# Stick-breaking attention: a quarter of the remainder subtraction goes to GpSimd, and the output accumulator alternates between two PSUM banks

## The chip, the cores and the metric

The kernel runs on one core of a Trainium2 chip. The metric is the device time of one execution in microseconds (us); the kernel before takes 3079.29 us, the median of three runs (3078.33 to 3082.39).

The engines are TensorE (PE, with its weight loads as PEld), VectorE (DVE), ScalarE (ACT), GpSimd (POOL) and SyncE (SP). Each runs its own list of instructions strictly in order and waits on semaphores that the other engines count up.

## What is computed

The program is two networks in a row: a block with differential and neighbourhood attention and a mixture of experts, and then two hybrid layers with retention and stick-breaking attention. Only the stick-breaking attention is changed. It runs once in each of the two hybrid layers, with 8 heads of width 64 over 1024 positions:

```python
z = jnp.einsum('bhqd,bhsd->bhqs', qi, k) * scale
log_beta = jax.nn.log_sigmoid(z)
log_keep = jnp.where(mask, jax.nn.log_sigmoid(-z), 0.0)
suffix = lax.cumsum(log_keep, axis=3, reverse=True) - log_keep
a = jnp.where(mask, jnp.exp(log_beta + suffix), 0.0)
return jnp.einsum('bhqs,bhse->bhqe', a, v)
```

The mask is strictly causal. The result is gated, joined with the retention's output and projected.

## The kernel before

`stick_breaking_phase` (from L2938) handles two heads at a time, stacked on the axis that the code calls `a`. There are four head pairs. For each pair it takes the queries in two halves of 512 columns, the later half (`half` = 1) first, and inside a half it goes over blocks `s` of 128 keys from the last to the first. One such step is a **unit**; a pair has 12 units, a layer 48. I number the units of a pair by **place**, 0 to 11. Causality cuts the columns on the diagonal: places 0 to 11 work on 128, 256, 384, 512, 512, 512, 512, 512, 128, 256, 384 and 512 columns per head, so on twice that many for both heads in one instruction.

A unit n passes these steps, each named after its function:

- `score` (PE, L3047): the score z in PSUM, in three matmuls per head on operands split into a rounded part and its remainder; on the diagonal also a mask.
- `copy_z` (ACT, L3123): z to SBUF. `cap` (DVE, L3187): minimum of z and 40 into the buffer `soft`.
- `exp` and `log` (ACT, L3129 and L3135): in place in `soft`. `soften` (DVE, L3192): maximum of z and that.
- The result is split into a rounded part `hi` and a remainder `lo` for TensorE: `hi` of head 0 by DVE at the end of `soften` (L3196), `hi` of head 1 by ACT in `high` (L3142), and `lo` of both heads by DVE in `split` (L3201), one subtraction of `hi` from `soft`.
- `add_up` (PE, L3061 and L3065): running sums over keys in the PSUM tile `psT`. `carry` (PE, L3075) adds the rest of the block, after `weigh` has read the sums.
- `weigh` (DVE, L3208): z minus the sums. `weights` (ACT, L3147): exponential of that.
- `multiply` (PE, L3088): weights times values, accumulated over a half in the PSUM bank `psO`. After the last unit of a half `gate_o` (DVE, L3215) multiplies the accumulator by the gate. The next half's first `multiply` waits for that.

The order on each engine is written out by hand, in one loop over n. PE: `add_up(n)`, `multiply(n-1)`, sometimes a `turn` (L3033, transposes for the next pair), `score(n+4)`, `carry(n)`. ACT: `exp(n+2)`, `log(n+2)`, `copy_z(n+3)`, `weights(n)`, `high(n+2)`, sometimes a `take` (L3115). DVE:

```python
weigh(n)
if n + LEAD < N:
    soften(n + LEAD)
cap(n + LEAD + 1)
if n + LEAD < N:
    split(n + LEAD)
if n > 0 and last(n - 1):
    gate_o(halves_before(n) - 1, n - 1)
if misc(n) is not None:
    lower(*misc(n), psM)
```

`LEAD` is 2. `turn`, `take` and `lower` (DVE, L3179) bring in the next pair's queries and keys in the PSUM bank `psM`, at places 3 to 6 of the first three pairs. GpSimd has no work in this phase. `soft` has two buffers, `hi` and `lo` three.

Of the kernel before, what the change touches and what calls it, by code (L numbers as in the profile page):

```python
# [5 lines left out]
F = mybir.dt.float32  # L6
# [4 lines left out]
ALU = mybir.AluOpType  # L11
# [2922 lines left out]
HS, DS = 8, 64  # L2934
# [3 lines left out]
def stick_breaking_phase(nc, k, tag, layer, proj, y, after):  # L2938
# [3 lines left out]
    UNITS = [(pair, half, s) for pair in range(HS // 2) for half in (1, 0) for s in range(4 * half + 3, -1, -1)]  # L2942
    N = len(UNITS)
    PER = N // (HS // 2)
    with ExitStack() as stack:
        s_ = Scope(nc, tag, stack)
        raw, v, con = k.stick_raw, k.stick_v, k.stick_con
        q_hi, q_lo, k_hi, k_lo = ([s_.sb(f"{n}{p}", [P, SEQ], R) for p in range(2)] for n in ("q_hi", "q_lo", "k_hi", "k_lo"))
        ZB, SPLIT_B, LEAD = 4, 3, 2
        z = [s_.sb(f"z{p}", [P, 2, CH]) for p in range(ZB)]  # L2950
        soft, w = ([s_.sb(f"{n}{p}", [P, 2, CH]) for p in range(2)] for n in ("soft", "w"))
# [1 line left out]
        mask_r, upto_r, past_r, ident_r = (s_.sb(n, [P, P], R) for n in ("mask_r", "upto_r", "past_r", "ident_r"))  # L2953
        psZ = [k.ps[:, 2 * p:2 * p + 2, :] for p in range(2)]
        psT = k.ps[:, 4:6, :]
        psO = k.ps[:, 6, :]
        psM = k.ps[:, 7, :]

        loaded = s_.sems("loaded", 2)
        con_done, turned, taken, lowered, scored, copied, capped, exped, logged, softed = (s_.sem(n) for n in (  # L2960
            "con_done", "turned", "taken", "lowered", "scored", "copied", "capped", "exped", "logged", "softed"))
        hi0_done, hi1_done, lo_done, summed, carried, weighed, w_done, product, o_taken = (s_.sem(n) for n in (
            "hi0_done", "hi1_done", "lo_done", "summed", "carried", "weighed", "w_done", "product", "o_taken"))
        block = s_.block()

        def part(ap):
# [6 lines left out]
        def cols(n):  # L2973
            return slice(off(n), CH)

        def first(n):
            return UNITS[n][2] == 4 * UNITS[n][1] + 3
# [4 lines left out]
        def halves_before(n):  # L2982

            return sum(last(m) for m in range(n))
# [5 lines left out]
        def misc(n):  # L2990


            pair, place = n // PER, n % PER
            if place in (3, 4, 5, 6) and pair + 1 < HS // 2:
                return pair + 1, place - 3
            return None

        def turns_before(n):
            return 4 + sum(misc(m) is not None for m in range(n))

        def wait_split_free(engine, n):

            if last(n):
                engine.wait_ge(summed, n + 1)
            else:
                engine.wait_ge(carried, carries_upto(n))

        @block.sync
        def _(sp):
            def load(pair):  # L3010
                for i in (1, 0):
                    first_col = S0 + i * SB + pair * 2 * DS
                    sp.dma_start(raw[i][:], part(proj[:, first_col:first_col + 2 * DS])).then_inc(loaded[i], 16)

            sp.wait_ge(turned, 4)
            load(1)
            load_early(sp, k, *after)
            sp.wait_ge(k.ret_stored, 16 * (layer + 1))
            load_rows_ahead(sp, k, y, DM - SB)
            for pair in range(2, HS // 2):  # L3020
                sp.wait_ge(turned, 4 * pair)
                load(pair)

        @block.tensor
        def _(pe):
            def turn(pair, group, bank):
                i, b = (1 - group // 2), 1 - group % 2
                if pair == 0:
                    pe.wait_ge(k.stick_loaded[i], 16 * (layer + 1))
                else:  # L3030
                    pe.wait_ge(loaded[i], 16 * pair)
                for t in range(4):
                    end = pe.transpose(bank[:, t * P:(t + 1) * P], raw[i][:, 4 * b + t, :], k.ident[:])  # L3033
                end.then_inc(turned, 1)

            def score(n):
                pair, half, s = UNITS[n]
                p = pair % 2
                pe.wait_ge(lowered, 4 * (pair + 1))
                if n >= 2:  # L3040
                    pe.wait_ge(copied, n - 1)
                qs, ks = slice(CH * half + off(n), CH * (half + 1)), slice(s * P, (s + 1) * P)
                diagonal = s >= 4 * half
                for i, (kk, qq) in enumerate(((k_hi, q_hi), (k_lo, q_hi), (k_hi, q_lo))):
                    for a in range(2):
                        head = slice(a * DS, (a + 1) * DS)
                        end = pe.matmul(psZ[n % 2][:, a, cols(n)], kk[p][head, ks], qq[p][head, qs],  # L3047
                                        start=(i == 0), stop=(i == 2 and not diagonal))
                if n == 0:
                    pe.wait_ge(con_done, 4)  # L3050
                if diagonal:
                    for a in range(2):
                        end = pe.matmul(psZ[n % 2][:, a, off(n):off(n) + P], ident_r[:], mask_r[:], start=False, stop=True)
                end.then_inc(scored, 1)

            def add_up(n):
                if first(n) and n > 0:
                    pe.wait_ge(weighed, n)
                for a in range(2):
                    pe.wait_ge((hi0_done, hi1_done)[a], n + 1)  # L3060
                    pe.matmul(psT[:, a, cols(n)], upto_r[:], hi[n % SPLIT_B][:, a, cols(n)], start=first(n), stop=False,  # L3061
                              skip_group_check=True)
                pe.wait_ge(lo_done, n + 1)
                for a in range(2):
                    end = pe.matmul(psT[:, a, cols(n)], upto_r[:], lo[n % SPLIT_B][:, a, cols(n)], start=False, stop=True,  # L3065
                                    skip_group_check=True)
                end.then_inc(summed, 1)

            def carry(n):
                if last(n):  # L3070
                    return
                pe.wait_ge(weighed, n + 1)
                for i, part_ in enumerate((hi, lo)):
                    for a in range(2):
                        end = pe.matmul(psT[:, a, cols(n)], past_r[:], part_[n % SPLIT_B][:, a, cols(n)], start=False, stop=(i == 1),  # L3075
                                        skip_group_check=True)
                end.then_inc(carried, 1)

            def multiply(n):
                pair, half, s = UNITS[n]  # L3080
                pe.wait_ge(w_done, n + 1)
                if n == 0:
                    pe.wait_ge(k.stick_v_loaded, 16 * (layer + 1))
                if first(n) and n > 0:
                    pe.wait_ge(o_taken, halves_before(n))
                for a in range(2):
                    ch = (2 * pair + a) * DS
                    end = pe.matmul(psO[a * DS:(a + 1) * DS, cols(n)], v[:, s, ch:ch + DS], w[n % 2][:, a, cols(n)],  # L3088
                                    start=first(n), stop=last(n), skip_group_check=True)
                end.then_inc(product, 1)  # L3090

            for group in range(4):
                turn(0, group, psZ[group // 2][:, group % 2, :])
            for n in range(LEAD + 2):
                score(n)
            for n in range(N):
                add_up(n)
                if n > 0:
                    multiply(n - 1)
                if misc(n) is not None:  # L3100
                    pe.wait_ge(lowered, turns_before(n))
                    turn(*misc(n), psM)
                if n + LEAD + 2 < N:
                    score(n + LEAD + 2)
                carry(n)
            multiply(N - 1)

        @block.scalar
        def _(act):
# [51 lines left out]
            for n in range(N):  # L3161
# [5 lines left out]
                if misc(n) is not None:  # L3167
                    take(*misc(n), psM)

        @block.vector  # L3170
        def _(dve):
            def lower(pair, group, bank):
# [9 lines left out]
            def cap(n):  # L3182
                if n < N:
                    dve.wait_ge(copied, n + 1)
                    if n >= 2:
                        dve.wait_ge(hi1_done, n - 1)
                    dve.tensor_scalar(soft[n % 2][:, :, cols(n)], z[n % ZB][:, :, cols(n)], Z_TOP, None, ALU.min).then_inc(capped, 1)  # L3187

            def soften(n):
# [7 lines left out]

            def split(n):
                dve.wait_ge(hi0_done, n + 1)
                dve.wait_ge(hi1_done, n + 1)  # L3200
                dve.tensor_tensor(lo[n % SPLIT_B][:, :, cols(n)], soft[n % 2][:, :, cols(n)], hi[n % SPLIT_B][:, :, cols(n)].bitcast(F),  # L3201
                                  ALU.subtract).then_inc(lo_done, 1)

            def weigh(n):
                dve.wait_ge(summed, n + 1)
# [4 lines left out]
            def gate_o(i, n):  # L3210

                pair, half = i // 2, 1 - i % 2
                dve.wait_ge(product, n + 1)
                own = k.gT[:, pair, half * CH:(half + 1) * CH]
                dve.tensor_tensor(own, psO, own, ALU.mult).then_inc(o_taken, 1)  # L3215

            for group in range(4):
                lower(0, group, psZ[group // 2][:, group % 2, :])
# [192 lines left out]
```

## Time and profile before

| | |
|---|---|
| median of three runs | 3079.29 us |
| the profiled execution's own time | 3080.26 us |
| span of its profile | 3078.7 us |
| busy in the span: PE / PEld / DVE / ACT / POOL | 91% / 71% / 56% / 40% / 10% |
| first layer's stick-breaking, 2038 to 2256 us | PE 188.6, DVE 185.2, ACT 179.8, POOL 0 us busy of 218 |
| second layer's, 2750 to 2972 us | PE 182.8, DVE 187.5, ACT 182.7, POOL 0 us busy of 222 |

The shares of the whole span average over phases of different nature: in the expert phase, for example, VectorE waits for TensorE. What matters here is the two stretches of about 220 us each in the lower rows, in which three engines are each busy for 82 to 86% of the time.

### The profile page before, as it was taken

Reading aid. Unit: us, or ns where it says so; the run is one execution under the profiler, and the core shown is the slowest. Engines: PE = TensorE matmul, PEld = TensorE weight load, DVE = VectorE, ACT = ScalarE, POOL = GpSimd, SP = SyncE. Lnnn points to the kernel's source line nnn. Section 1 sums busy time; section 2 is a strip of 40 time slices with the busy share of each in tenths; the row PEclk is TensorE's granted clock in tenths of the full one; section 3 lists DMA queues with packets and bytes.
Section 4 is the critical chain, followed back from the end, with each engine's and each line's share of the span. In section 5 each row is a group of like instructions: output and inputs, shape, how many; then the busy total and the mean of one; then the engine's idle time right before and its main releaser. Section 6 shows DMA issues by size and latency. Waiting matters only on the chain. (4 is left out here: it accounts for less than half of the span.)

```text
span 3078.7 us, 60657 instructions
## 1 busy us (share of the span) xinstructions
PE 2786.8 (91%) x24014; PEld 2192.2 (71%) x24014; DVE 1739.2 (56%) x3280; ACT 1243.8 (40%) x2040; POOL 310.0 (10%) x468
## 2 busy tenths in 40 slices
PE   7999897999869999999698999878888999968878
PEld 6787565777648888877486888755567888765557
DVE  4762787775151222222255677478955667559874
ACT  4332565785130100000164322268832322248861
POOL 0000564000032222222100000000000000000000
PEclk9999898999989999999799999989889999989999
DMA  5222764212369999999764133541044223270024
GB/s 181 93 75 68 240 197 137 76 50 84 127 251 337 381 381 383 380 385 379 274 205 135 55 110 114 163 122 28 1 148 160 69 90 112 87 220 15 15 86 140
DMA packets 226425, 504.77 MB, mean 164 GB/s; under 512 B 30337, under 2 KB 102849, under 8 KB 201537
## 3 DMA queue, kind: packets, MB, share of 16 engines
q1 hardware_dynamic: 202448, 448.57, 40.7%
q0 software_dynamic: 22640, 53.42, 6.4%
q8 instruction: 122, 2.00, 0.3%
q14 instruction: 63, 0.51, 0.1%
q10 hardware_dynamic: 1152, 0.27, 0.0%
HBM read 414.04 MB, written 93.66 MB: 165 GB/s over the span
## 5 line engine op out<-in xcount | busy, mean ns | idle before, releaser
L1975 PE MATMUL ps<-w_up,ex_xT 128*32 128x128 f32 x3072 | 347.0, 274 | 0.0
L1973 PE MATMUL ps<-w_up,ex_xT 128*32 128x384 f32 x3072 | 342.8, 490 | 4.4 <-DMA w_up<-in_w_dram 3.3
L1975 PEld LDWEIGHTS ps<-w_up,ex_xT 128*32 128x32 f32 x3072 | 332.6, 110 | 0.6
L1913 DVE TENSOR_TENSOR ex_hid<-ps,ex_act 32x128 f32<-32x128 f32 x96 | 28.2, 294 | 287.0 <-PE ps L1975 286.2
L927 ACT CAST next_w<-early 128x512 fp32r<-128x512 f32 x128 | 79.5, 621 | 256.7 <-PE ps L1245 219.5
L2000 PE MATMUL ps<-w_down,ex_hT 128*32 128x512 f32 (+1 forms) x1536 | 177.0, 494 | 4.1 <-DMA w_down<-in_w_dram 3.9
L2002 PE MATMUL ps<-w_down,ex_hT 128*32 128x256 f32 x768 | 177.0, 385 | 0.0
L1029 DVE TENSOR_TENSOR next_w<-early,next_w 128x512 fp32r<-128x512 f32 x128 | 88.3, 691 | 134.5 <-ACT next_w L927 133.7
L694 PE MATMUL ps<-mix_in_wh,mix_in_xh 128*128 128x512 f32 x384 | 152.4, 397 | 7.3 <-DVE mix_in_xl L474 3.7
L695 PE MATMUL ps<-mix_in_wl,mix_in_xh 128*128 128x512 f32 x384 | 150.7, 392 | 0.0
L696 PE MATMUL ps<-mix_in_wh,mix_in_xl 128*128 128x512 f32 x384 | 150.4, 392 | 0.0
L298 POOL DMA_DIRECT2D x<-y x12 | 6.4, 538 | 1272.7 <-PE ps L674 1272.7
L1922 DVE COPY ex_y<-ps 32x256 f32<-32x256 f32 x93 | 39.7, 427 | 160.0 <-PE ps L2002 159.2
L1973 PEld LDWEIGHTS ps<-w_up,ex_xT 128*32 128x32 f32 x3072 | 120.1, 110 | 12.3 <-DMA w_up<-in_w_dram 7.6
L3088 PE MATMUL ps<-stick_w,stick_v 128*64 128x512 f32 (+3 forms) x384 | 91.1, 556 | 38.3 <-DVE gT L3215 35.8
L2643 DVE CUSTOM_DVE_ANT_0 na_sc<-ps,na_bias 128x512 f32<-128x512 f32 x128 | 83.0, 686 | 51.8 <-ACT na_e L2613 29.2
L1243 PE MATMUL ps<-next_w,in_sh 128*128 128x512 f32 x288 | 112.0, 389 | 0.0
L1244 PE MATMUL ps<-next_w,in_sh 128*128 128x512 f32 x288 | 112.0, 389 | 0.0
L1245 PE MATMUL ps<-next_w,in_sl 128*128 128x512 f32 x288 | 112.0, 389 | 0.0
L3192 DVE TENSOR_TENSOR stick_soft<-stick_z,stick_soft 128x256 f32<-128x256 f32 (+2 forms) x96 | 91.7, 955 | 21.2 <-ACT stick_soft L3135 19.9
L1243 PE MATMUL ps<-next_w,next_x 128*128 128x512 f32 x256 | 102.5, 400 | 0.0
L1871 ACT COPY ex_xT<-ps 128x768 f32<-128x768 f32 x33 | 26.3, 798 | 188.3 <-PE ps L1954 188.3
(521 smaller groups left out, 7404.7 us busy)
## 6 DMA issues: line engine op xcount, KB each, us to landing
w_up<-in_w_dram SPq DMA_DIRECT2D x128, 1024.0 KB, 14.3
w_down<-in_w_dram SPq DMA_DIRECT2D x64, 1024.0 KB, 14.8
proj<-in_st SPq DMA_DIRECT2D x104, 256.0 KB, 2.1
da_w_ada<-in_w_ada_dram SPq DMA_DIRECT2D x32, 768.0 KB, 4.9
in_right<-in_w_in_dram SPq DMA_DIRECT2D x16, 1024.0 KB, 5.9
early<-in_w_in_dram SPq DMA_DIRECT2D x14, 1024.0 KB, 6.0
x<-proj SPq DMA_DIRECT2D x24, 512.0 KB, 6.7
proj<-mix_in_out SPq DMA_DIRECT2D x40, 256.0 KB, 2.0
```

What stands on the lines that cost most here:

```text
L694: pe.matmul(o, xh[:, kt, tok], wb[0], start=(kt == 0), stop=False)
L695: pe.matmul(o, xh[:, kt, tok], wb[1], start=False, stop=False)
L696: last = pe.matmul(o, xl[:, kt, tok], wb[0], start=False, stop=(kt == KT - 1))
L1243: pe.matmul(o, h[:, j, cols], wh[:, n % RING, :], start=first, stop=False, skip_group_check=n >= PLAIN)
L1244: pe.matmul(o, h[:, j, cols], wl[:, n % RING, :], start=False, stop=False, skip_group_check=n >= PLAIN)
L1245: return pe.matmul(o, l[:, j, cols], wh[:, n % RING, :], start=False, stop=end, skip_group_check=n >= PLAIN)
L1973: pe.matmul(o[group(g), :], tokens[g], wh[j][:, q, 0:HM], start=first, stop=end)
L1975: last = pe.matmul(o[BR:P, g * HQ:(g + 1) * HQ], tokens[g], wh[j][:, q, HM:], start=first and g == 0, stop=end, skip_group_check=True)
L2000: pe.matmul(psY[group(g), cols], hT[:, q, group(g)], wy[j][:, i, cols], start=first, stop=end)
L2002: last = pe.matmul(psY[BR:P, g * YQ:(g + 1) * YQ], hT[:, q, group(g)], wy[j][:, i, YM:], start=first and g != 1, stop=end, skip_group_chec ...
L3088: end = pe.matmul(psO[a * DS:(a + 1) * DS, cols(n)], v[:, s, ch:ch + DS], w[n % 2][:, a, cols(n)], start=first(n), stop=last(n), skip_grou ...
L3192: dve.tensor_tensor(ap, z[n % ZB][:, :, cols(n)], ap, ALU.max).then_inc(softed, 1)
```

## The change

```diff
-        psO = k.ps[:, 6, :]
+        psO = [k.ps[:, 7 - half, :] for half in range(2)]
...
-                pe.wait_ge(lo_done, n + 1)
                 for a in range(2):
+                    pe.wait_ge((lo0_done, lo1_done)[a], n + 1)
                     end = pe.matmul(psT[:, a, cols(n)], upto_r[:], lo[n % SPLIT_B][:, a, cols(n)], start=False, stop=True,
...
-                if first(n) and n > 0:
-                    pe.wait_ge(o_taken, halves_before(n))
+                if first(n) and halves_before(n) > 1:
+                    pe.wait_ge(o_taken, halves_before(n) - 1)
+                if first(n) and half == 0:
+                    pe.wait_ge(lowered, turns_before(n))
...
                     pe.wait_ge(lowered, turns_before(n))
+                    if misc(n)[0] > 1 and misc(n)[1] == 0:
+                        pe.wait_ge(o_taken, 2 * UNITS[n][0])
                     turn(*misc(n), psM)
...
+        @block.gpsimd
+        def _(pool):
+            for n in range(N):
+                pool.wait_ge(hi1_done, n + 1)
+                if n >= SPLIT_B:
+                    wait_split_free(pool, n - SPLIT_B)
+                pool.tensor_tensor(lo[n % SPLIT_B][:, 1, cols(n)], soft[n % 2][:, 1, cols(n)], hi[n % SPLIT_B][:, 1, cols(n)].bitcast(F),
+                                   ALU.subtract).then_inc(lo1_done, 1)
...
                         dve.wait_ge(hi1_done, n - 1)
+                        dve.wait_ge(lo1_done, n - 1)
...
             def split(n):
                 dve.wait_ge(hi0_done, n + 1)
-                dve.wait_ge(hi1_done, n + 1)
-                dve.tensor_tensor(lo[n % SPLIT_B][:, :, cols(n)], soft[n % 2][:, :, cols(n)], hi[n % SPLIT_B][:, :, cols(n)].bitcast(F),
-                                  ALU.subtract).then_inc(lo_done, 1)
+                dve.tensor_tensor(lo[n % SPLIT_B][:, 0, cols(n)], soft[n % 2][:, 0, cols(n)], hi[n % SPLIT_B][:, 0, cols(n)].bitcast(F),
+                                  ALU.subtract).then_inc(lo0_done, 1)
...
-                dve.tensor_tensor(own, psO, own, ALU.mult).then_inc(o_taken, 1)
+                dve.tensor_tensor(own, psO[half], own, ALU.mult).then_inc(o_taken, 1)
```

`split` on VectorE now does head 0 alone and waits only for `hi` of head 0, which VectorE itself makes. The subtraction of head 1 is GpSimd's, released by `high` on ScalarE. The two halves of a pair accumulate in bank 6 and bank 7 in turn, so the first `multiply` of a half waits for the `gate_o` of the half before the last one. Bank 7 is also `psM`; two waits keep `turn` and `multiply` apart there.

On VectorE, this is the order before, in the middle of the first pair (the row that ends in `stick_k_lo` or `stick_q_lo` is a `lower`, the one with `stick_lo` the `split`):

```order
L3187 TENSOR_SCALAR stick_soft<-stick_z 128x1024
L3201 TENSOR_TENSOR stick_lo<-stick_soft,stick_hi 128x1024
L3179 SCALAR_TENSOR_TENSOR stick_k_lo<-ps,stick_k_hi 128x512
L3208 TENSOR_TENSOR stick_w<-stick_z,ps 128x1024
L3192 TENSOR_TENSOR stick_soft<-stick_z,stick_soft 128x1024
L3196 CAST stick_hi<-stick_soft 128x512
```

And with the change, at the same place:

```order
L3201 TENSOR_SCALAR stick_soft<-stick_z 128x1024
L3214 TENSOR_TENSOR stick_lo<-stick_soft,stick_hi 128x512
L3192 SCALAR_TENSOR_TENSOR stick_k_lo<-ps,stick_k_hi 128x512
L3221 TENSOR_TENSOR stick_w<-stick_z,ps 128x1024
L3206 TENSOR_TENSOR stick_soft<-stick_z,stick_soft 128x1024
L3210 CAST stick_hi<-stick_soft 128x512
```

The order is the same and the `split` is half as wide. On GpSimd, which had no instruction in the phase, stand 48 new ones in each layer; this is a piece of them, from one pair into its second half:

```order
L3180 TENSOR_TENSOR stick_lo<-stick_soft,stick_hi 128x128
L3180 TENSOR_TENSOR stick_lo<-stick_soft,stick_hi 128x256
L3180 TENSOR_TENSOR stick_lo<-stick_soft,stick_hi 128x384
L3180 TENSOR_TENSOR stick_lo<-stick_soft,stick_hi 128x512 x5
L3180 TENSOR_TENSOR stick_lo<-stick_soft,stick_hi 128x128
```

One instruction per unit has moved, with both of its inputs and its output in SBUF. The order on TensorE and ScalarE is unchanged.

## Rows read from the trace of the kernel before

**Rows 1.** Busy time per stretch, two pairs; columns: stretch, us, engines, PEclk, DMA, GB/s.

```profile
2102.26:2153.72 51.46, 45.19 (x242) 27.77 (x240) 46.16 (x68) 44.55 (x65) 0.00 (x0) 0.90 0.08 21
2870.90:2922.30 51.40, 44.83 (x242) 27.79 (x240) 46.24 (x67) 44.54 (x65) 0.00 (x0) 0.90 0.00 1
```

**Rows 2.** Waits of the first of them, 2102.3 to 2153.7; total, times, longest.

```profile
PE ps L3088 <- DVE gT L3215: 5.0, 2, 2.5
ACT stick_w L3147 <- DVE stick_w L3208: 4.0, 5, 1.4
DVE stick_w L3208 <- PE ps L3065: 1.9, 2, 1.2
ACT stick_soft L3129 <- DVE stick_soft L3187: 1.7, 4, 0.4
DVE stick_soft L3192 <- ACT stick_soft L3135: 1.3, 2, 0.7
DVE stick_lo L3201 <- ACT stick_hi L3142: 0.7, 2, 0.5
```

**Rows 3.** Groups by line and form, VectorE's split, 2038 to 2256 us.

```profile
L3201 DVE TENSOR_TENSOR stick_lo<-stick_soft,stick_hi 128x1024 fp32r<-128x1024 f32 x24 | 29.3, 1223 | 1.6 <-ACT stick_hi L3142 0.3
L3201 DVE TENSOR_TENSOR stick_lo<-stick_soft,stick_hi 128x768 fp32r<-128x768 f32 x8 | 7.6, 951 | 0.0
L3201 DVE TENSOR_TENSOR stick_lo<-stick_soft,stick_hi 128x512 fp32r<-128x512 f32 x8 | 5.5, 691 | 0.6
```

**Rows 4.** Timeline around the split of place 4; columns: start, us, engine, line.

```profile
2113.78 0.62 ACT L3142 CAST stick_hi<-stick_soft 128x512 fp32r<-128x512 f32 x1 [0.16 <-DVE stick_soft L3192]
2113.78 0.43 DVE L3196 CAST stick_hi<-stick_soft 128x512 fp32r<-128x512 f32 x1
2114.13 0.69 DVE L3187 TENSOR_SCALAR stick_soft<-stick_z 128x1024 f32<-128x1024 f32 x1
2114.73 1.22 DVE L3201 TENSOR_TENSOR stick_lo<-stick_soft,stick_hi 128x1024 fp32r<-128x1024 f32 x1
```

**Rows 5.** Timeline around the split of place 5.

```profile
2118.63 0.69 DVE L3187 TENSOR_SCALAR stick_soft<-stick_z 128x1024 f32<-128x1024 f32 x1
2118.76 0.61 ACT L3142 CAST stick_hi<-stick_soft 128x512 fp32r<-128x512 f32 x1
2119.47 1.23 DVE L3201 TENSOR_TENSOR stick_lo<-stick_soft,stick_hi 128x1024 fp32r<-128x1024 f32 x1
```

**Rows 6.** Timeline in the first block's attention, GpSimd beside VectorE.

```profile
470.81 2.12 DVE L2332 SCALAR_TENSOR_TENSOR da_w<-da_e,da_coef 128x1024 f32<-128x1024 f32 x1
470.84 1.00 POOL L2157 TENSOR_TENSOR da_m_gained<-da_m_gained,da_m_norm 128x384 f32<-128x384 f32 x1
476.57 1.28 DVE L2332 SCALAR_TENSOR_TENSOR da_w<-da_e,da_coef 128x1024 f32<-128x1024 f32 x1
477.01 1.71 POOL L2157 TENSOR_TENSOR da_m_gained<-da_m_gained,da_m_norm 128x384 f32<-128x384 f32 x1
477.85 1.03 DVE L2346 TENSOR_TENSOR da_junk<-early 128x128 f32<-128x128 f32 x1
```

**Rows 7.** The same two VectorE lines over the kernel; ns min/median/max.

```profile
L2346 DVE TENSOR_TENSOR da_junk<-early x32: 266/278/1027, 333.7 to 515.0; 128x128 f32<-128x128 f32 x32
L2332 DVE SCALAR_TENSOR_TENSOR da_w<-da_e,da_coef x32: 1283/1285/2119, 317.8 to 508.8; 128x1024 f32<-128x1024 f32 x32
```

**Rows 8.** GpSimd's two-input instructions elsewhere, groups by line.

```profile
L2507 POOL TENSOR_TENSOR early<-early,att_rs 128x512 f32<-128x512 f32 x8 | 8.1, 1037 | 0.0
L1722 POOL TENSOR_TENSOR ex_idx_own<-ex_idx,ex_nothing 96x2 int32<-96x2 int32 x33 | 6.1, 186 | 206.8 <-PE ps L1954 205.0 <-DMA ex_idx<-slot_rows 1.8
```

**Rows 9.** Timeline after the gate of a half: places 1 and 2.

```profile
2106.69 0.68 DVE L3208 TENSOR_TENSOR stick_w<-stick_z,ps 128x512 f32<-128x512 f32 x1
2107.52 1.23 DVE L3192 TENSOR_TENSOR stick_soft<-stick_z,stick_soft 128x1024 f32<-128x1024 f32 x1
2111.66 0.95 DVE L3208 TENSOR_TENSOR stick_w<-stick_z,ps 128x768 f32<-128x768 f32 x1 [0.72 <-PE ps L3065]
```

More of the change, by code:

```diff
@@ L2961, in stick_breaking_phase @@
             "con_done", "turned", "taken", "lowered", "scored", "copied", "capped", "exped", "logged", "softed"))
-        hi0_done, hi1_done, lo_done, summed, carried, weighed, w_done, product, o_taken = (s_.sem(n) for n in (
-            "hi0_done", "hi1_done", "lo_done", "summed", "carried", "weighed", "w_done", "product", "o_taken"))
+        hi0_done, hi1_done, lo0_done, lo1_done, summed, carried, weighed, w_done, product, o_taken = (s_.sem(n) for n in (
+            "hi0_done", "hi1_done", "lo0_done", "lo1_done", "summed", "carried", "weighed", "w_done", "product", "o_taken"))
         block = s_.block()
@@ L3083, in multiply @@
                     pe.wait_ge(k.stick_v_loaded, 16 * (layer + 1))
-                if first(n) and n > 0:
-                    pe.wait_ge(o_taken, halves_before(n))
+                if first(n) and halves_before(n) > 1:
+                    pe.wait_ge(o_taken, halves_before(n) - 1)
+                if first(n) and half == 0:
+                    pe.wait_ge(lowered, turns_before(n))
                 for a in range(2):
                     ch = (2 * pair + a) * DS
-                    end = pe.matmul(psO[a * DS:(a + 1) * DS, cols(n)], v[:, s, ch:ch + DS], w[n % 2][:, a, cols(n)],
+                    end = pe.matmul(psO[half][a * DS:(a + 1) * DS, cols(n)], v[:, s, ch:ch + DS], w[n % 2][:, a, cols(n)],
                                     start=first(n), stop=last(n), skip_group_check=True)
```

## Prediction
> **What bounds the kernel now.** I read first the busy time by stretch. A head pair of the stick-breaking phase takes 51.46 us, and another one, in the other layer, the same to within 0.1 us [rows 1]; there are eight, so each 0.1 us per pair is worth 0.8 us of the whole. Inside a pair VectorE is busy for 46.2, PE for 45 and ScalarE for 44.6 us. No engine can be relieved of much before the next one binds: an ideal pair would still take ScalarE's 44.6 us. The table of waits is to be read second, for who is late. ScalarE waits for VectorE for 4.0 and 1.7 us per pair; VectorE waits for PE 1.9, for ScalarE's `log` 1.3 and for its `high` 0.7; PE waits 5.0 us for `gate_o`, twice 2.5 [rows 2]. VectorE is thus idle for only some 4 us of 51 and is what the others wait for: it sets the pace, most of all on the units of full width at places 3 to 5, where its list runs without a gap. Shortening its list is the right place to look. What decides is whether the work that leaves it really leaves it. For that I read, third, GpSimd's few two-input instructions in other phases of the same trace, and what VectorE did beside them.
>
> **What leaves VectorE.** A `split` of 1024 elements takes 1.223 us, of 768 0.951, of 512 0.691 [rows 3]: 0.133 us less for each 128. Halved, a full unit saves 0.53, the 384-column unit 0.40, the 256-column unit 0.27 and the 128-column unit 0.13. A pair has 6 full units and 2 of each other kind: 3.18 + 0.80 + 0.54 + 0.26 = **4.78 us per pair**. Not all of it counts. Behind the splits of 128 and 256 columns VectorE next waits for something that it doesn't itself delay: the `log` of the 384-column unit (1.3 us per pair, two waits [rows 2]), a `take`, or the sums of PE. I count those four splits, 0.80 us, as worth nothing, and 3.98 us remain.
>
> **What the new instruction costs.** Rows of GpSimd with two full inputs show 1.00 us for 384 elements [rows 6] and 0.186 for 2 [rows 8], so 2.13 ns per element and, on that line, 1.27 us for 512 columns. The lower bound is the 1.04 us of a 512-wide row whose second input is one number per 128 elements [rows 8]; the upper, in proportion to width, 1.33. I take 1.27, since the new instruction has two full inputs.
>
> It does not run beside VectorE freely. In the first block a two-input VectorE instruction that takes 0.278 us as a rule took 1.03 us beside GpSimd, and one of 1.285 us took 2.12 [rows 6, 7]; and GpSimd's instruction that takes 1.00 us took 1.71 when it met a VectorE instruction already running. In each case one stood still until the other was through. In detail: GpSimd at 477.01 finished at 478.72, so its 1.00 us began at 477.72, which is 0.13 before the row of VectorE's 476.57 + 1.28 = 477.85 ends; VectorE's 0.278 us finished at 478.88, so began at 478.60, 0.12 before GpSimd's row ends; in the other case (2.12 against 1.285, GpSimd's end at 471.84) 0.19 before. I take 0.15.
>
> Which comes first in the changed kernel? GpSimd is released by `high`, VectorE goes on with `cap` and then `split`. At place 4 `high` ends at 2114.40, `cap` at 2114.82, and `split` starts 0.09 before that end [rows 4]. A waiting engine starts about 0.1 us after its release (`high` ends at 2119.37 and `split` starts at 2119.47 [rows 5]). So GpSimd asks at 2114.50, during `cap`, and `split` asks at 2114.73. GpSimd is first in line, gets its turn 0.13 before the end of `cap`, and VectorE loses, counted from `split`'s old start, -0.13 + 0.09 + 1.27 - 0.15 = **1.08 us**: twice the 0.53 that it saved. For 384 columns it is 1.00 - 0.19 = 0.81 against 0.40. That `cap`, with one input, holds GpSimd off at all no row shows. If it doesn't, GpSimd starts at its request, some 0.2 us earlier, and each block is 0.2 us shorter; I keep that as a bound and take the case with the waiting, because every row in which the two met shows waiting. The Trainium skill (SBUF — State Buffer, section "Who interferes with whom") says that the two engines share a port pair that is held for a whole instruction, and that a copy or a tensor-scalar instruction in a two-port mode holds it as a two-input one does. By this `cap` does hold GpSimd off; without it the sum below would be 6 x 0.2 = 1.2 us per pair less, 3071 us. The rows on two-input instructions agree with it; for `cap` no run here shows it.
>
> Of a pair's units, places 2, 3, 4, 6 and 10 look like place 4 in the timeline: `high` is over about 0.3 us before the old `split`. In the other seven `high` ended after or with `cap`, as at place 5 [rows 5]; there `split`, which no longer waits for `high`, starts before GpSimd asks, and GpSimd runs beside `lower` and `weigh`, which read PSUM and one SBUF tensor. Place 5 I move to the first group: once the blocks before it make VectorE later, `weights` waits for `weigh`, and `high` then follows `soften` at once and ends inside `cap`, as at place 4. At places 7 and 11 the `cap` between is only 256 wide and over in time. So four full and two 384-column units are blocked: 4 x 1.08 + 2 x 0.81 = **5.94 us per pair**.
>
> **What waits go.** The gate's wait: `multiply` no longer holds PE for 2.5 us twice per pair. VectorE's 0.72 us wait for PE at place 2 [rows 9] is its consequence and goes; the other wait for PE, 1.2 us at place 11, follows a chain through `carry` and `add_up` that starts from `weigh` and stays. Most of PE's 5.0 us is therefore worth nothing: `weigh` of the next unit stands behind `gate_o` on VectorE anyway. With the 0.08 us by which instructions on VectorE normally overlap, 0.80 us go. `split`'s waits for `high` at full units, seen as gaps of 0.1 us where 0.09 of overlap was normal, go at places 5, 7 and 11: about 0.2 each, 0.6. VectorE's gap before `soften` at place 3 (2106.69 + 0.68 to 2107.52, with the lost overlap 0.23 [rows 9]) and its twin in the other half swallow 0.46 of the blocks. Together 1.86.
>
> **What is added at no cost.** `cap` now also waits for GpSimd's remainder of two units earlier: GpSimd ends at the latest 1.3 us into the next round, and `cap` stands behind `weigh` and `soften` there, 2.4 us on full units; on the shortest GpSimd may hold `soften` for 0.2 us, ahead of a wait for PE. `add_up` needs the remainder most of a round after it is asked for. The two waits for `lowered` and `o_taken` on bank 7 come three places after what they wait for. If these covers were gone, it would be GpSimd's own 1.27 us. The 96 more waits on PE fall into its idle 6 us per pair.
>
> **Sum.** 5.94 - 3.98 - 1.86 = +0.1 us per pair, 0.8 us in all, on the profiled execution's 3080.26, so 3081; the median of the runs is 1.0 lower. I forecast **no change, 3080 us**. With 1.04 instead of 1.27 us it would be 4 x 0.23 = 0.9 less per pair, 3073; with 1.33, 4 x 0.06 more, 3082. My places carry an error of about one block either way, 1 us per pair, 8 us. This case's own range is 3068 to 3092. The Trainium skill (GPSIMD Engine Reference, section "Elementwise — side-by-side cycle accounting") puts such an instruction at 1.96 times VectorE's time: an estimate of 1.35 us from VectorE's 0.691, and a sum of about 3083.
>
> **Rival 1: GpSimd comes second everywhere.** If VectorE's back-to-back instructions keep their turn, or ScalarE stays just late enough that `split` is always asked first, no block falls on VectorE. Then 3.98 + 0.80 + 0.6 = 5.4 us leave its list per pair. Then ScalarE binds, and the pair can shorten by no more than ScalarE waits for VectorE. Its waits for `weigh`, 4.0 us per pair [rows 2], can go; those for `cap`, 1.7, stay, since `cap` follows ScalarE's own `copy_z`. Between half of the 4.0 and all of it I take 3 us per pair: 3080 - 24 = **3056**. For it: once ScalarE binds, `high` comes after `weights` and thus late, so the state feeds itself. Against: at place 4 GpSimd's request leads by 0.23 us.
>
> **Rival 2, slower: GpSimd comes first everywhere.** The blocked state feeds itself too: a later VectorE makes ScalarE wait for `weigh`, and then `high` follows `soften` at once. If that reaches places 7 and 11 and the narrow units, the blocks are 2 x 1.08 more, 2 x 0.54 (256 columns, 0.73 us) and 2 x 0.27 (128, 0.46 us): 3.8 us, of which the 0.8 of savings that counted for nothing swallow part. That is +3.0 per pair: 3080 + 24 = **3104**. It turns slower than the noise with a seventh blocked unit, if that is a full one: 1.08 x 8 = 9 us. Against: with a `cap` of 256 elements `split` is asked some 0.2 us before GpSimd.
>
> **How the numbers follow.** 0.2%, about 6 us, is what a measurement can tell from no change. I give the forecast 0.55, rival 1 0.27, rival 2 0.18. Of the forecast's case a quarter lies below 3073, half within, a quarter above 3085. Faster: 0.55 x 0.25 + 0.27 = 0.40; same: 0.30; slower: 0.14 + 0.16 = 0.30. The range 3054 to 3098 takes in nearly all of the first case, most of rival 1 and the nearer edge of rival 2.
>
> **What would show it.** GpSimd rows of 1.27 us (or 1.04), and longer where it waited; `split` rows on VectorE of 1.6 to 1.8 us instead of 0.69 at places 2, 3, 4, 5, 6 and 10, and 0.69 at the others; no wait of `multiply` for `gT`; a pair of 51.5 us. All `split` rows at 0.69 would be rival 1, nearly all long rival 2. The forecast is wrong if the pair moves by over 0.8 us.

## Result, and the profile after

The changed kernel takes **3089.77 us** (median of 20 runs, 3084.30 to 3094.69), the kernel before 3080.45 us (20 runs, 3074.26 to 3084.61). The ratio is **1.0032, 95% interval 1.0026 to 1.0038**: slower by 0.3%, about 9 us. That is inside the range of the prediction, but its likeliest case was no change, so its sum is wrong by about 9 us. All busy times below come from the profiled executions: the span before is 3078.7 us, after 3089.9.

Two pairs after, the busy time by stretch, in the columns of [rows 1]:

```profile
2101.67:2154.90 53.23, 45.30 (x242) 27.70 (x240) 46.51 (x68) 45.05 (x65) 14.22 (x13) 0.90 0.07 20
2154.90:2206.98 52.08, 44.19 (x242) 26.96 (x240) 46.58 (x67) 45.12 (x65) 14.19 (x13) 0.93 0.00 1
```

VectorE (the third engine, 46.5 us) is as busy as before although half of every `split` (half, not the quarter that the title says) has gone to GpSimd (the fifth, 14.2 us): what left its list came back as waiting inside its rows. The groups by line and form, 2038 to 2259 us, which answer to [rows 3], show where:

```profile
L3214 DVE TENSOR_TENSOR stick_lo<-stick_soft,stick_hi 128x512 fp32r<-128x512 f32 x24 | 33.8, 1410 | 0.0
L3214 DVE TENSOR_TENSOR stick_lo<-stick_soft,stick_hi 128x384 fp32r<-128x384 f32 x8 | 10.9, 1366 | 0.0
L3214 DVE TENSOR_TENSOR stick_lo<-stick_soft,stick_hi 128x256 fp32r<-128x256 f32 x8 | 3.9, 484 | 0.0
```

An instruction of 128x512, 0.691 us before [rows 3], takes 1.410 on average, and more than the 1.223 of the twice as wide one. Of the eight 256-column ones one is long. The timeline at place 4, to be read beside [rows 4], shows one block (other engines' lines left out):

```profile
2113.57 0.62 ACT L3146 CAST stick_hi<-stick_soft 128x512 fp32r<-128x512 f32 x1
...
2113.92 0.69 DVE L3201 TENSOR_SCALAR stick_soft<-stick_z 128x1024 f32<-128x1024 f32 x1
2114.27 1.47 POOL L3180 TENSOR_TENSOR stick_lo<-stick_soft,stick_hi 128x512 fp32r<-128x512 f32 x1 [3.28 <-ACT stick_hi L3146]
...
2114.52 1.77 DVE L3214 TENSOR_TENSOR stick_lo<-stick_soft,stick_hi 128x512 fp32r<-128x512 f32 x1
```

`high` on ScalarE ends at 2114.19, GpSimd starts 0.08 later, while VectorE is in `cap`; `split` follows at 2114.52 and ends at 2116.29, 0.55 after GpSimd's end at 2115.74. Less its own 0.69 it began work at 2115.60.

The waits of the first of these two pairs, 2101.67 to 2154.90, answer to [rows 2] (total, times, longest):

```profile
PE ps L3075 <- DVE stick_w L3221: 5.7, 3, 1.9
ACT stick_w L3151 <- DVE stick_w L3221: 5.2, 6, 2.3
DVE stick_w L3221 <- PE ps L3065: 3.4, 3, 2.8
DVE stick_soft L3206 <- ACT stick_soft L3139: 2.2, 2, 1.1
```

PE no longer waits 5.0 us for `gate_o`; it waits 5.7 for `weigh` before `carry`, a wait that is not among PE's in the same pair before. ScalarE waits longer for `weigh` (5.2 against 4.0), and VectorE longer for PE's sums (3.4 against 1.9).

To see where in a pair the time goes, I took the start of every `weigh` from the timeline: the time from one to the next is the round of a place. Means over the eight pairs (for place 11 over the six that another pair follows), added up in groups of rounds, in us. A `split` in the round of a place belongs to the unit two places later, so the six blocks fall into the rounds 0 to 4 and 8:

| rounds | before | forecast change | after | measured change |
|---|---|---|---|---|
| 0 and 1 | 9.14 | -0.07 | 9.62 | +0.48 |
| 2 to 4 | 14.44 | +1.45 | 15.69 | +1.25 |
| 5 and 6 | 8.42 | -0.73 | 8.09 | -0.33 |
| 7 | 3.32 | 0 | 2.87 | -0.45 |
| 8 to 11 | 15.43 | -0.55 | 15.54 | +0.11 |
| sum | 50.75 | +0.1 | 51.81 | +1.06 |

The forecast column is the prediction's own terms, put on the rounds in which they fall (rounds 2 to 4, for example: three blocks of 1.08 less 0.53 each, less 0.2 for a wait of `split`). Eight times 1.06 is 8.5 of the 11.2 us between the two spans.

### The profile page after: what moved, and what is told of

It reads as the page before. It is cut to its first block and busy times, and to the rows that moved or that the text cites. A ratio compares the mean times of both kernels' runs of the same rounds, so it can differ in the third digit from the quotient of the medians.

```text
span 3089.9 us, 60747 instructions
## 1 busy us (share of the span) xinstructions
PE 2789.7 (90%) x24014; PEld 2194.1 (71%) x24014; DVE 1743.3 (56%) x3280; ACT 1247.8 (40%) x2040; POOL 423.6 (14%) x564
## 5 line engine op out<-in xcount | busy, mean ns | idle before, releaser
L3180 POOL TENSOR_TENSOR stick_lo<-stick_soft,stick_hi 128x128 fp32r<-128x128 f32 (+2 forms) x96 | 113.5, 1183 | 1097.3 <-ACT stick_hi L3146 1063.0
L3221 DVE TENSOR_TENSOR stick_w<-stick_z,ps 128x256 f32<-128x256 f32 (+2 forms) x96 | 90.7, 945 | 25.7 <-PE ps L3065 25.7
L3214 DVE TENSOR_TENSOR stick_lo<-stick_soft,stick_hi 128x128 fp32r<-128x128 f32 (+2 forms) x96 | 102.4, 1067 | 0.1
```

The costliest lines, as they stand in the source:

```text
L3180: pool.tensor_tensor(lo[n % SPLIT_B][:, 1, cols(n)], soft[n % 2][:, 1, cols(n)], hi[n % SPLIT_B][:, 1, cols(n)].bitcast(F), ALU.subtract). ...
L3214: dve.tensor_tensor(lo[n % SPLIT_B][:, 0, cols(n)], soft[n % 2][:, 0, cols(n)], hi[n % SPLIT_B][:, 0, cols(n)].bitcast(F), ALU.subtract).t ...
```

## Experiments

Theory A was the prediction's mechanism: GpSimd's instruction and VectorE's `split` exclude each other, GpSimd wins wherever `high` ends inside `cap`, and that costs more than the narrower `split` saves. Its rivals are named with each run. The diffs are against the changed kernel, unless said. Per-pair changes are sums of rounds as in the table above, each from the one profiled execution of its kernel, against the kernel before.

**Only the two banks.** GpSimd's loop goes, VectorE subtracts for both heads again:

```diff
-        @block.gpsimd
...
-                dve.tensor_tensor(lo[n % SPLIT_B][:, 0, cols(n)], soft[n % 2][:, 0, cols(n)], hi[n % SPLIT_B][:, 0, cols(n)].bitcast(F),
+                dve.wait_ge(hi1_done, n + 1)
+                dve.tensor_tensor(lo[n % SPLIT_B][:, :, cols(n)], soft[n % 2][:, :, cols(n)], hi[n % SPLIT_B][:, :, cols(n)].bitcast(F),
```

> Only the two PSUM banks; the subtraction of both heads stays on VectorE as before. Theory A (the blocks on VectorE by GpSimd's instruction cost the time, the banks only take away VectorE's wait of 0.72 us per pair at place 2): 8 x 0.72 = 6 us faster than before at the most, so 3074 to 3080 us. Rival B (the banks themselves cost, by moving PE's idle time to another place where the clock falls): slower than before, about 3088 us.

Measured: 3075.84 us, 0.9982 (0.9972 to 0.9991); per pair -0.55. The banks alone are a small gain, as A had it; the loss comes with GpSimd.

**Only GpSimd.** One accumulator bank again, with the old wait:

```diff
-        psO = [k.ps[:, 7 - half, :] for half in range(2)]
+        psO = k.ps[:, 6, :]
...
-                if first(n) and halves_before(n) > 1:
-                    pe.wait_ge(o_taken, halves_before(n) - 1)
+                if first(n) and n > 0:
+                    pe.wait_ge(o_taken, halves_before(n))
```

> Only GpSimd's half of the subtraction; one PSUM bank as before. Theory A: the same six blocked units per pair with split at 1.36 and 1.77 us, and PE's wait for the gate is back, so at least the 9 us of the change and up to 6 us more: 3089 to 3096 us. Rival B: no slower than before, 3076 to 3082 us.

Measured: 3096.62 us, 1.0051 (1.0037 to 1.0065), just over the upper edge. The wait for the gate is back and longer than before (5.0 us, twice 2.5), because `gate_o` stands behind the blocked `split`; with one bank and no block it is twice 2.1 in a pair of the run with one bank below:

```profile
PE ps L3088 <- DVE gT L3224: 5.8, 2, 2.9
```

**GpSimd behind `split`.** The same work, but GpSimd asks only when VectorE's `split` is through, so it runs beside `lower` and `weigh`, which have one operand in PSUM:

```diff
                 pool.wait_ge(hi1_done, n + 1)
+                pool.wait_ge(lo0_done, n + 1)
```

> The change with one wait more: GpSimd also waits for VectorE's split of the same unit, so that it never asks first. It then runs beside lower and weigh. Theory A: every split of 512 columns at 0.69 us, the state of rival 1 of the prediction, 3 us per pair less than before: about 3056 us. Rival C (the loss comes from the hand-over: the remainder of head 1 reaches add_up and cap late): GpSimd now ends up to 0.7 us later than in the change, so slower than the change, above 3092 us.

Measured: **3053.93 us, 0.9911 (0.9896 to 0.9926)**; per pair -2.95. This one line beats both kernels. The groups by line and form, 2038 to 2245 us:

```profile
L3181 POOL TENSOR_TENSOR stick_lo<-stick_soft,stick_hi 128x512 fp32r<-128x512 f32 x24 | 30.8, 1283 | 79.7 <-DVE stick_lo L3215 76.5 <-ACT stick_hi L3146 3.2
L3215 DVE TENSOR_TENSOR stick_lo<-stick_soft,stick_hi 128x512 fp32r<-128x512 f32 x24 | 16.4, 684 | 0.0
L3181 POOL TENSOR_TENSOR stick_lo<-stick_soft,stick_hi 128x384 fp32r<-128x384 f32 x8 | 8.0, 1002 | 25.2 <-DVE stick_lo L3215 25.2
...
L3181 POOL TENSOR_TENSOR stick_lo<-stick_soft,stick_hi 128x256 fp32r<-128x256 f32 x8 | 5.8, 729 | 26.4 <-DVE stick_lo L3215 26.4
L3215 DVE TENSOR_TENSOR stick_lo<-stick_soft,stick_hi 128x384 fp32r<-128x384 f32 x8 | 4.4, 551 | 0.0
```

Every `split` is back at its own length, and GpSimd's time alone can be read: 1.283 us for 512 columns, 1.002 for 384. A pair by stretch, and the waits of the same pair (2097.54 to 2145.69 us):

```profile
2097.54:2145.69 48.15, 41.78 (x242) 25.19 (x240) 41.56 (x68) 44.36 (x65) 12.08 (x12) 1.00 0.08 23
```

```profile
DVE stick_soft L3207 <- ACT stick_soft L3139: 5.0, 8, 1.1
...
PE ps L3075 <- DVE stick_w L3222: 3.8, 4, 1.1
...
ACT stick_soft L3133 <- DVE stick_soft L3202: 1.7, 5, 0.4
...
ACT stick_w L3151 <- DVE stick_w L3222: 0.9, 2, 0.7
```

The roles have changed: VectorE now waits 5.0 us for ScalarE's `log`, ScalarE only 0.9 for `weigh`. ScalarE, busy for 44.36 of 48.15 us, is now the fullest engine.

**No subtraction for head 1.** This leaves the remainder of head 1 out (zeros in its place): what would it give if the work cost nothing anywhere?

```diff
-            for n in range(N):
...
+            for b in range(SPLIT_B):
+                pool.memset(lo[b][:, 1, :].bitcast(F), 0.0).then_inc(lo1_done, 1)
```

> The change with the remainder of head 1 left out: it is kept at zero, GpSimd only clears the three buffers once. It bounds what VectorE's shorter list is worth with no block at all. Theory A: as the run with GpSimd behind split or a little faster, 3048 to 3058 us. Rival D (ScalarE and PE bind as soon as VectorE is shorter, so that the list was not what set the pace): within 6 us of before, 3074 us or more.

Measured: 3057.77 us, 0.9924 (0.9910 to 0.9938); per pair -2.89, every group of rounds within 0.1 us of the run before. So GpSimd's 12.1 us per pair, placed behind `split`, cost the pair nothing that can be measured. And the ceiling of the whole idea is about 2.9 us per pair, though 4.6 left VectorE's list (46.16 us busy before, 41.56 in the third experiment).

**Unblocking one width at a time.** The wait of the third experiment for the 384-column units alone, and in a second kernel for the full ones alone:

```diff
+                if off(n) == P:
+                    pool.wait_ge(lo0_done, n + 1)
```

> As the run with GpSimd behind split, but GpSimd waits for split only at the two units per pair with 384 columns (places 2 and 10); the four full blocked units stay blocked. Theory A with the step that the prediction missed (the block at place 10 makes PE wait before carry, its clock falls, and weigh of place 11 waits for the slow chain): the two blocks of 0.81 us go, and the 0.6 to 0.9 us that place 10's round grew by as well: 2.2 to 2.5 us per pair less than the change, 18 to 20 us, about 3071 us. If the chain behind place 10 has nothing to do with that block: 1.6 us per pair, 3077 us, and the round of place 10 still takes 4.2 us in the trace.

```diff
+                if off(n) == 0:
+                    pool.wait_ge(lo0_done, n + 1)
```

> The counterpart: GpSimd waits for split at the units of 512 columns alone, the two units of 384 columns stay blocked. Theory A: the rounds of places 1 to 4 fall to those of the run with GpSimd behind split (4.20, 4.50, 5.01 and 4.80 us against 4.61, 4.75, 5.47 and 5.47), and place 6 from 4.11 to 3.7 if its growth was the full units' delay carried on by ScalarE; places 0 and 8 to 10 stay long. 2 to 2.5 us per pair less than the change: 3069 to 3074 us. If the growth of place 6 is the 384-column units' doing, its round stays at 4.1.

Measured: 384 columns 3079.97 us, 0.9995 (0.9986 to 1.0004), full units 3067.74, 0.9953 (0.9939 to 0.9966). The first gave about half of the gain that A expected, the second a little more than expected. By the rounds, in us per pair:

| rounds | after | 384 unblocked | full unblocked | all unblocked | no subtraction |
|---|---|---|---|---|---|
| 0 and 1 | 9.62 | 9.49 | 8.53 | 8.53 | 8.52 |
| 2 to 4 | 15.69 | 15.68 | 14.31 | 14.31 | 14.31 |
| 5 and 6 | 8.09 | 8.01 | 8.07 | 8.08 | 8.07 |
| 7 | 2.87 | 2.87 | 2.87 | 2.87 | 2.87 |
| 8 to 11 | 15.54 | 14.54 | 15.29 | 14.01 | 14.09 |
| sum, against before | +1.06 | -0.14 | -1.68 | -2.95 | -2.89 |

The two widths nearly add up: 1.06 + 0.14 = 1.2 for the two 384-column blocks, 1.06 + 1.68 = 2.74 for the four full ones, together 3.9, and 1.06 + 2.95 = 4.0 for all six. The block at place 2 (in round 0) costs almost nothing: freed alone, rounds 0 and 1 gain 0.13 us, because the wait that it had covered comes back in round 1 (0.56 us for `log`, in the second pair of the layer). Of the 1.2 us, 1.0 lies in rounds 8 to 11, and belongs to the block at place 10; the next section says how.

**One bank again, GpSimd behind `split`.** The edits of the second and the third experiment together.

> GpSimd behind split, but with the one PSUM bank of before, so that multiply waits for the gate again. The two banks alone were worth 0.2% in the run without GpSimd. Theory A: the wait of 2.5 us twice per pair and the fallen clock behind it cost about as much here, 5 to 10 us: 3059 to 3064 us. If, with VectorE no longer the bound, PE's wait hides wholly: 3054 us as with two banks.

Measured: 3059.77 us, 0.9939 (0.9925 to 0.9952); per pair -2.17. The banks are worth 0.8 us per pair here and 0.55 alone.

**Relieving ScalarE next.** On top of the third experiment, VectorE rounds `hi` for both heads and `high` leaves ScalarE:

```diff
-                high(n + LEAD)
...
-                dve.tensor_copy(hi[n % SPLIT_B][:, 0, cols(n)], soft[n % 2][:, 0, cols(n)]).then_inc(hi0_done, 1)
+                dve.tensor_copy(hi[n % SPLIT_B][:, :, cols(n)], soft[n % 2][:, :, cols(n)]).then_inc(hi0_done, 1)
```

> A try for a faster version: GpSimd behind split, and the rounded part of head 1 made by VectorE together with that of head 0 in one instruction, instead of by ScalarE, which is the busiest engine in the run with GpSimd behind split (86 of 100 us, VectorE 81). ScalarE loses 0.62 us per full unit, VectorE gains 0.26. If ScalarE sets the pace there: 1 to 2 us per pair faster, 3038 to 3046 us. If the round trip between the engines sets it: no faster than 3054 us.

Measured: 3068.73 us, 0.9961 (0.9948 to 0.9975): slower than the third experiment, so the gain that was hoped for did not come. A pair by stretch, and its waits (2095.17 to 2144.85 us):

```profile
2095.17:2144.85 49.68, 43.13 (x244) 26.12 (x240) 43.59 (x67) 39.60 (x53) 12.08 (x12) 0.97 0.08 22
```

```profile
ACT stick_soft L3133 <- DVE stick_soft L3191: 8.5, 12, 1.4
```

ScalarE has 4.8 us less to do (39.60 against 44.36) and the pair is 1.5 us longer: `exp` now waits 8.5 us for `cap` (1.7 in the third experiment). ScalarE comes to it earlier, and `cap` stands behind the wider rounding on VectorE, which takes 0.694 us on full units instead of 0.427; the two were not told apart. So ScalarE's busy time alone did not set the pace of the third experiment; the way from ScalarE to VectorE and back counts as well.

## Why the prediction was right and wrong

- **GpSimd's time: right.** 1.27, 1.00, 0.73 and 0.46 us were taken from a line through two rows; alone it takes 1.283, 1.002, 0.729 (rows above) and 0.460 for 128 columns.
- **Which units are blocked: right.** Long `split` rows stand at places 2, 3, 4, 5, 6 and 10 in every pair, and only at the start of each layer at two more. The row at place 4 grew by 1.77 - 0.69 = 1.08 us, the forecast to the hundredth; at 384 columns 1.366 - 0.551 = 0.82 against 0.81.
- **`cap` holds GpSimd off: right**, and now a row shows it. GpSimd's instruction, 1.283 alone, took 1.47 where it met `cap`: it ended at 2115.74, so began work at 2114.46, 0.15 before `cap`'s row ends at 2114.61. It is so in all 48 blocks: GpSimd asks 0.29 to 0.45 us before the end of `cap`'s row, and by the same reckoning its work begins 0.12 to 0.15 before that end. This is the rule of the Trainium skill (SBUF — State Buffer, section "Who interferes with whom"), by which a tensor-scalar instruction can hold the shared ports too; the trace agrees with 1.47 against 1.283 us.
- **The banks: right in size.** 0.80 us per pair were forecast, 0.55 and 0.8 measured.
- **The sum: wrong.** It set 5.94 us of blocks against 3.98 + 1.86 = 5.84 of savings and removed waits. With all blocks gone, in the third experiment and in the fourth, the savings are worth **2.95 and 2.89**. And the blocks cost the pair **4.0**, not 5.94. Both terms were too large, the savings by 2.9 and the blocks by 1.9, and the difference, 1.0 us per pair or some 8 us, is the miss. That two errors of this size nearly cancel, so that the time fell inside the range, is luck. By the prediction's own sign of being wrong, a pair that moves by over 0.8 us, its likeliest case failed: the mean pair moved by 1.06. (Split this way, from the unblocked kernel; a saving is worth more while VectorE is late, so another order of undoing would share it out differently, with the same net.)

The step that failed is the one that counted the narrower splits ("Not all of it counts ... 3.98 us remain") and the vanished waits at full value, as if VectorE set the pace everywhere once shortened. The prediction had the limit at hand: its first rival says that a pair can shorten by no more than ScalarE waits for VectorE, and puts that at 3 us, which is what was measured. (The 3 was a middle taken between 2 and 4, so that the nearness is partly luck.) The limit should have stood in the sum too. The unblocked kernel shows what took the place: VectorE's wait for `log`, 1.3 us per pair in [rows 2], is 5.0 there. By rounds: in 5 and 6 the saving at place 7 was put at 0.73, and every kernel with a halved `split`, even the one without head 1's subtraction, gets 0.31 to 0.41; the timeline after shows VectorE in the round of place 6 waiting 0.38 us for `add_up`, so that part of what round 5 gains is given back. In 0 and 1 the unblocked kernels gain 0.6 where the terms without blocks make 1.7. Against that, round 7, whose 256-column `split` was counted as worth nothing, is 0.45 shorter in the changed kernel and in the unblocked ones.

A second sentence fell with it: "the other wait for PE, 1.2 us at place 11, ... stays". In the pairs that another one follows it grew to as much as 2.99, and in the third experiment it is about 0.36. The chain after, in the second pair of the layer: the block at place 10 delays `gate_o` and `weigh` of place 9, PE stands before `carry` for 1.89 us, then its granted clock falls, its sums come late, and VectorE waits:

```profile
2144.58 0.79 PE L3075 MATMUL ps<-stick_hi,stick_past_r 128*128 128x256 f32 x2 [1.89 <-DVE stick_w L3221]
2146.24 0.84 PE L3065 MATMUL ps<-stick_lo,stick_upto_r 128*128 128x384 f32 x2
```

```profile
2152.03 1.22 DVE L3221 TENSOR_TENSOR stick_w<-stick_z,ps 128x1024 f32<-128x1024 f32 x1 [2.82 <-PE ps L3065]
```

With only the 384-column units unblocked the wait at the same place is 1.15 us:

```profile
2150.00 1.22 DVE L3223 TENSOR_TENSOR stick_w<-stick_z,ps 128x1024 f32<-128x1024 f32 x1 [1.15 <-PE ps L3065]
```

So PE's idle time at the gate, judged worthless, did not become useful: with the bank free, PE reached the next dependence on the same late VectorE.

The sum also has no term for PE's clock. Of the 0.96 us by which the pair missed the forecast, 0.66 lie in rounds 8 to 11, and there the clock decides. In the first pair of the first layer after, the granted clock stays at 1.00 in the rounds of places 9 and 10. The two take 5.92 us, and rounds 8 to 11 take 14.08, as without any block (14.01 and 14.09), although the block at place 10 is there. In the other five pairs that another one follows, the clock in these two rounds is 0.50 to 0.81, and they take 7.05 to 8.35 us. (Before, it is 0.60 to 1.00, and they take 7.67 to 7.75.) The run with the full units unblocked, which keeps that block, shows the same: 5.92 us in two pairs at 1.00, 7.07 to 8.47 in four at 0.50 to 0.90. So the block at place 10 costs its 1.0 us only where the clock falls. The figures above hold a part of this: the round of place 10 takes 3.64 us before, 4.22 after and 3.05 in the third experiment, a difference of 1.2 within the 4.0 and of 0.6 within the 2.95.

**Rival 1** had the right price and the wrong condition: nothing in the changed kernel makes GpSimd come second at the six places, but one more wait does, and 3053.9 stands against its 3056. **Rival 2** did not occur: places 7 and 11 and the narrow units are not blocked, but for two narrow ones at the start of each layer.

## What to carry to other kernels

Here GpSimd took work off VectorE only where it did not ask ahead of an instruction of VectorE that excludes it. Order it, with a semaphore, behind VectorE's last such instruction and beside those that read PSUM: that one wait turned +0.3% into -0.9%. And when several engines are each over 80% busy, cap the savings on one by the waits of the others for it before setting them against a cost.

## What the runs showed of the hardware

- Back-to-back instructions don't keep VectorE its turn: at place 4 GpSimd, waiting since 2114.27, went ahead of a `split` that was next on VectorE. The prediction had inferred it from three meetings; here it decides all 48 blocks of the six places.
- PE's clock after the wait before `carry` was not the same in each pair. In the first pair of the layer PE also waited 1.90 us there, the round of place 10 took 2.93 us, and the granted clock stayed at 1.00 (2.4 GHz); in the second pair the same wait of 1.89 us was followed by 6 us at 0.50 (1.2 GHz), and that round took 4.91. Busy time by stretch, first pair, then second, from the wait on:

```profile
2092.00:2095.00 3.00, 1.39 (x10) 1.14 (x10) 2.96 (x5) 2.39 (x5) 0.00 (x0) 1.00 0.00 0
2095.00:2098.00 3.00, 2.86 (x19) 2.04 (x19) 2.96 (x8) 2.69 (x6) 1.72 (x2) 1.00 0.00 0
```

```profile
2142.70:2144.50 1.80, 0.00 (x0) 0.00 (x0) 1.80 (x4) 1.76 (x3) 0.22 (x1) 0.78 0.00 0
2144.50:2150.50 6.00, 5.92 (x22) 4.29 (x23) 4.45 (x10) 4.92 (x10) 2.12 (x2) 0.50 0.00 0
```

The length of that wait alone does not decide it; what does, stays open. In the third experiment the clock is at 1.00 over the whole pair shown, where the pair before the change had 0.90 [rows 1]; how much of the 2.95 us is the clock's, beyond the round of place 10, was not tried.
